# Last projection of an encoder layer: three passes over kept weights, squares summed by TensorE

### What is the reference?

```python
def rms_norm(t, g):
    tf = t.astype(jnp.float32)
    y = tf * lax.rsqrt(jnp.mean(tf * tf, axis=-1, keepdims=True) + RMS_EPS)
    return (y * g.astype(jnp.float32)).astype(t.dtype)

def reference(x, mem, ...):
    # windowed attention and short convolution, gated, projected, added to x
    # memory cross-attention, added to x
        hf = rms_norm(x, g_ffn[l])
        x = x + (jax.nn.silu(hf @ w_gate[l]) * (hf @ w_up[l])) @ w_down[l]
    return rms_norm(x, g_final)
```

### What does the change do?

The second tile's last projection is run in three passes of 512, 256 and 256 tokens (`PASSES`). Its weights come in four pieces of four chunks (512 KB), which stay in their buffers for all three passes; the first tile uses the same four pieces. Every chunk's square is kept in a place of its own (`sqL`), and TensorE adds it to the pass's sum in PSUM by one float32 matmul, three or four chunks after the projection of that chunk (`LAST_PAIRS` is 0, so no pair is added ahead of it). Neither VectorE nor GpSimd adds squares of this projection. The reciprocal root is written to the PSUM bank, where VectorE reads it, and to SBUF, where GpSimd reads it. In the second and third pass the scaling of the pass before is spread over chunks 7 to 14. ScalarE issues half of the third pass's stores.

```diff
-        for p in range(8):
+        for p in range(8 if fg < LASTG else 4):
...
-LAST_RING = SquareRing([(hf, "dve" if c % 2 else "pool") for hf, c in CO], 4, closed=(15,))
+PASSES = ((0, 0, 512), (1, 0, 256), (1, 256, 256))
+FINAL_POOL = ((1, 3, 5, 7, 9, 11, 13, 15), (1, 3, 5, 7, 9, 11, 13, 15), (1, 4, 7, 10, 12, 14))
+LAST_PAIRS = 0
...
+        hF = self.hT.rearrange("p a b c -> p (a b c)").bitcast(F32).rearrange("p (a b) -> p a b", b=HW)
+        self.sqL = (hF, self.view(x, F32, (16, 256)), hF[:, :, 0:256])
...
         if it + 1 < NT:
-            for p in range(8):
+            for p in range(4):
                 w = last_weights(p)
-                for x in range(2):
-                    project([("last", it, 2 * p + x, hf) for hf in range(2)], w, last_h, last_ready, KC=2 * half, k0=2 * half * x)
+                for x in range(4):
+                    project([("last", it, 4 * p + x, hf) for hf in range(2)], w, last_h, last_ready, KC=2 * half, k0=2 * half * x)
                 spent()
-        else:
-            for hf in range(2):
-                for p in range(8):
-                    w = last_weights(p)
-                    for x in range(2):
-                        project([("last", it, 2 * p + x, hf)], w, lambda i, k: last_h(hf, k), lambda i, k: last_ready(hf, k), KC=2 * half, k0=2 * half * x)
-                    spent()
-                    if hf == 1 and p == 0:
-                        token_sums(("RL", 0), ring_parts("last", it, LAST_RING, 0))
-            token_sums(("RL", 1), ring_parts("last", it, LAST_RING, 1))
+            return
+        landed, wl = zip(*[held("down", LASTG, p) for p in range(4)])
+        wl = [w.rearrange("p (k c) -> p k c", c=128) for w in wl]
+        sums = {}
+
+        def sum_last(p, c):
+            hf, lo, n = PASSES[p]
+            if c == 0:
+                sums[p] = take("RL", p)
+                pin("RL", p)
+            if p == 0 and c < 2 * LAST_PAIRS:
+                pe.wait_ge("last pair", c // 2)
+            else:
+                pe.wait_ge("sq", "last", p, c)
+            mm = e.matmul(sums[p][:, 0:n], m.onesF, m.sqL[p][:, c, 0:n], start=c == 0, stop=c == 15)
+            if c == 15:
+                mm.then_inc(*made("RL", p))
+
+        later = {}
+        for p in range(3):
+            for c in range(16):
+                later.setdefault(16 * p + c + (3, 4, 3)[p], []).append((p, c))
+        for s in range(52):
+            p, c = s // 16, s % 16
+            if p < 3:
+                hf, lo, n = PASSES[p]
+                pe.wait_ge(*landed[c // 4])
+                out = take("last", it, c, p)
+                for k in range(2 * half):
+                    pe.wait_ge(*last_ready(hf, k))
+                    mm = e.matmul(out[:, 0:n], wl[c // 4][:, 2 * half * (c % 4) + k, :], last_h(hf, k)[:, lo:lo + n], start=k == 0, stop=k == 2 * half - 1)
+                mm.then_inc(*made("last", it, c, p))
+            for q, cq in later.get(s, ()):
+                sum_last(q, cq)
+        spent(4)
...
+    def last_part(p, c):
+        hf, lo, n = PASSES[p]
+        key = ("last", 1, c, p)
+        x = m.xT[:, hf, c, lo:lo + n]
+        bank = product(*key)
+        dve.wait_ge(*added_before(1, LASTG, hf, c))
+        e.tensor_tensor(x, bank[:, 0:n], x, ALU.add).then_inc(*dve.tick("x3", 1, LASTG, p, c, empties=key))
+
+    def final_part(p, c):
+        hf, lo, n = PASSES[p]
+        if c in FINAL_POOL[p]:
+            return
+        o = m.xT[:, hf, c, lo:lo + n]
+        dve.wait_ge("rstd", "bank fin", p)
+        e.scalar_tensor_tensor(o, o, m.gain(3, c), m.bank(b.bank["RL", p])[:, 0:n], ALU.mult, ALU.mult).then_inc(*dve.tick("final", 1, p, c))
...
         else:
-            for hf in range(2):
+            for p in range(3):
                 for c in range(16):
-                    i = 16 * hf + c
-                    last_add(it, hf, c)
-                    add_squares("last", it, LAST_RING, LAST_RING.after[i], m.sq4)
-                    if hf == 1 and c >= 1:
-                        dve.wait_ge("rstd", it, "fin", 0)
-                        final_chunk(it, 0, c - 1, m.rstd[:, 0, :])
-            final_chunk(it, 0, 15, m.rstd[:, 0, :])
-            add_squares("last", it, LAST_RING, LAST_RING.tail, m.sq4)
-            dve.wait_ge("rstd", it, "fin", 1)
-            for c in range(0, 16, 2):
-                final_chunk(it, 1, c, m.rstd[:, 1, :])
+                    last_part(p, c)
+                    if p and 7 <= c < 15:
+                        final_part(p - 1, 2 * (c - 7))
+            for c in range(16):
+                final_part(2, c)
...
+    def last_root(p):
+        hf, lo, n = PASSES[p]
+        s = m.rstd[:, hf, lo:lo + n]
+        act.wait_ge("eps")
+        bank = product("RL", p)[:, 0:n]
+        e.activation(s, bank, AF.Ln, bias=m.epsb, scale=1.0 / D).then_inc(*act.tick("ln", "last", p))
+        act.wait_ge("ln", "last", p)
+        e.activation(bank, s, AF.Exp, scale=-0.5).then_inc(*act.tick("rstd", "bank fin", p))
+        e.activation(s, s, AF.Exp, scale=-0.5).then_inc(*act.tick("rstd", 1, "fin", p))
+
+    def last_gain(p, c):
+        hf, lo, n = PASSES[p]
+        if c not in FINAL_POOL[p]:
+            return
+        o = m.xT[:, hf, c, lo:lo + n]
+        act.wait_ge("sq", "last", p, c)
+        e.activation(o, o, AF.Copy, scale=m.gain(3, c)).then_inc(*act.tick("fin gain", 1, p, c))
...
-            for hf in range(2):
+            for p in range(3):
+                hf, lo, n = PASSES[p]
                 for c in range(16):
-                    act.wait_ge("x3", it, LASTG, hf, c)
-                    square("last", it, LAST_RING, 16 * hf + c, m.xT[:, hf, c, :], m.sq4)
-                    if hf == 1 and c == 0:
-                        rsqrt(("RL", 0), m.rstd[:, 0, :], product("RL", 0), None, "rstd", it, "fin", 0)
-            rsqrt(("RL", 1), m.rstd[:, 1, :], product("RL", 1), None, "rstd", it, "fin", 1)
+                    if p and c == 3:
+                        last_root(p - 1)
+                    if p and 7 <= c < 15:
+                        last_gain(p - 1, 2 * (c - 7) + 1)
+                    act.wait_ge("x3", it, LASTG, p, c)
+                    if p == 2:
+                        act.wait_ge("mm", "RL", 0)
+                    e.activation(m.sqL[p][:, c, 0:n], m.xT[:, hf, c, lo:lo + n], AF.Square).then_inc(*act.tick("sq", "last", p, c))
+            last_root(2)
+            for c in FINAL_POOL[2]:
+                last_gain(2, c)
             for c in range(1, 16, 2):
-                o = m.xT[:, 1, c, :]
-                e.activation(o, o, AF.Copy, scale=m.gain(3, c)).then_inc(*act.tick("fin gain", it, 1, c))
+                act.wait_ge("final", it, 2, c)
+                landing = act.landed("last out", c // 2, "out", it, 2, c)
+                e.dma_start(out=d.out[2 * it + 1, :, c, 256:512], in_=m.xT[:, 1, c, 256:512]).then_inc(*landing)
...
-                if i < 16 and i % 2:
+                if i < 16 and i % 4 == 3:
                     weights()
                 next_h(i)
         else:
-            for hf in range(2):
-                for c in range(16):
-                    if c % 2:
-                        weights()
-                    add_squares("last", it, LAST_RING, LAST_RING.after[16 * hf + c], m.sq4)
-            add_squares("last", it, LAST_RING, LAST_RING.tail, m.sq4)
-            for c in range(1, 16, 2):
-                o = m.xT[:, 1, c, :]
-                pool.wait_ge("fin gain", it, 1, c)
-                pool.wait_ge("rstd", it, "fin", 1)
-                e.tensor_tensor(o, o, m.rstd[:, 1, :], ALU.mult).then_inc(*pool.tick("final", it, 1, c))
+            for i in range(LAST_PAIRS):
+                pool.wait_ge("sq", "last", 0, 2 * i)
+                pool.wait_ge("sq", "last", 0, 2 * i + 1)
+                a = m.sqL[0][:, 2 * i, :]
+                e.tensor_tensor(a, a, m.sqL[0][:, 2 * i + 1, :], ALU.add).then_inc(*pool.tick("last pair", i))
+            for p in range(3):
+                hf, lo, n = PASSES[p]
+                for c in FINAL_POOL[p]:
+                    o = m.xT[:, hf, c, lo:lo + n]
+                    pool.wait_ge("fin gain", it, p, c)
+                    pool.wait_ge("rstd", it, "fin", p)
+                    e.tensor_tensor(o, o, m.rstd[:, hf, lo:lo + n], ALU.mult).then_inc(*pool.tick("final", it, p, c))
...
-            for hf in range(2):
-                for c in range(16):
-                    out(it, hf, c)
+            for p, (hf, lo, n) in enumerate(PASSES):
+                for c in range(0, 16, 2 if p == 2 else 1):
+                    sp.wait_ge("final", it, p, c)
+                    place = n_out[0] % 8
+                    n_out[0] += 1
+                    landing = sp.landed("out", place, "out", it, p, c)
+                    e.dma_start(out=d.out[2 * it + hf, :, c, lo:lo + n], in_=m.xT[:, hf, c, lo:lo + n]).then_inc(*landing)
```

(22 more changed lines are left out.)

### Where does the old version spend its time?

One profiled execution on the slowest core, in us unless ns is written; L12 is line 12 of the kernel. 1 busy time (PEld: TensorE's weight loads), 2 busy tenths in 40 slices (PEclk: granted clock), 3 DMA queues, 4 the chain that ended last, 5 costly groups with the idle time before them and its releaser, 6 DMA issues.

```text
span 3312.6 us, 50556 instructions; the slowest of 8 cores (3292.9 to 3312.6 us)
## 1 busy us (share of the span) xinstructions
PE 3196.2 (96%) x15419; PEld 1474.2 (45%) x15419; DVE 2113.9 (64%) x3170; ACT 1054.6 (32%) x1974; POOL 1256.5 (38%) x1265
## 2 busy tenths in 40 slices
PE   7999999999999999999999999999999999999995
PEld 4455444444344444444444444444434444444442
DVE  5855555576765756566557656657676665757667
ACT  3234322336422222222313432223552222222223
POOL 4544232243432424243245422324353442424334
PEclk9799999999999999999999999999999999999997
DMA  8645556583355455554693445458435655666655
GB/s 190 102 68 80 84 88 90 90 183 63 65 97 104 93 108 97 101 102 90 122 253 66 67 70 88 83 90 190 72 67 111 125 115 99 119 139 125 133 93 143
DMA packets 118211, 353.22 MB, mean 107 GB/s; under 512 B 13120, under 2 KB 17600, under 8 KB 117952
## 3 DMA queue, kind: packets, MB, share of 16 engines
q0 software_dynamic: 73296, 260.11, 47.9%
q1 hardware_dynamic: 44656, 89.88, 8.5%
HBM read 584.85 MB, written 25.17 MB: 184 GB/s over the span
## 4 chain that ended last, share of the span: by engine, by line
PE 84%; DVE 6%; issue 4%; DMA 2%; POOL 2%; ACT 1%; DVEq 0%; POOLq 0%; ACTq 0%
PE ps L997 61%; PE ps L575 17%; DMA arena<-wp 2%; POOL arena L2212 1%; DVE arena L1544 1%; DVE arena L1658 1%; PE ps L855 1%; PE ps L1029 1%; PE ps L637 1%; PE ps L644 1%; PE ps L628 1%; ACT ps L2056 1%; DVE arena L1108 1%; PE ps L591 1%; PE ps L599 1%
## 5 line engine op out<-in xcount | busy, mean ns | idle before, releaser
L997 PE MATMUL ps<-arena 128*128 128x512 bf16 x10416 | 2258.2, 379 | 22.4 <-ACT ps L2056 12.6
L997 PEld LDWEIGHTS ps<-arena 128*128 128x128 bf16 x10416 | 1014.7, 98 | 1264.6 <-issue 52.8
L2200 POOL DMA_DIRECT2D arena<-wp x508 | 282.5, 556 | 1428.4 <-PE ps L997 1038.0
L575 PE MATMUL ps<-arena 128*128 128x512 bf16 (+1 forms) x2656 | 606.8, 389 | 14.8 <-DVE arena L1119 7.4
L2056 ACT ACTIVATE ps<-ps 128x512 f32<-128x512 f32 x242 | 141.0, 582 | 906.7 <-PE ps L997 814.4
L575 PEld LDWEIGHTS ps<-arena 128*128 128x128 bf16 x2656 | 264.3, 100 | 338.2 <-issue 89.2
L1596 DVE TENSOR_TENSOR ps<-ps,arena 128x512 f32<-128x512 f32 x162 | 112.7, 697 | 402.9 <-PE ps L997 402.8
L2465 POOL TENSOR_TENSOR arena<-arena 128x512 f32<-128x512 f32 x160 | 212.4, 1348 | 177.6 <-ACT arena L2065 98.9
L1537 DVE TENSOR_TENSOR arena<-arena 128x1024 bf16<-128x1024 bf16 (+1 forms) x242 | 257.8, 1084 | 8.5 <-DMA arena<-wp 8.5
L1658 DVE TENSOR_TENSOR arena<-ps,arena 128x512 f32<-128x512 f32 x320 | 209.8, 681 | 68.5 <-PE ps L997 62.6
L1544 DVE TENSOR_TENSOR arena<-arena 128x1024 bf16<-128x1024 bf16 (+1 forms) x242 | 195.1, 824 | 0.0
(11 more groups left out here) (181 smaller groups left out, 2510.0 us busy)
## 6 DMA issues: line engine op xcount, KB each, us to landing
arena<-wp POOLq DMA_DIRECT2D x484, 512.0 KB, 5.9
arena<-xT SPq DMA_DIRECT2D x48, 512.0 KB, 18.9
arena<-xT SPq DMA_DIRECT2D x64, 256.0 KB, 8.2
arena<-kept SPq DMA_DIRECT2D x64, 256.0 KB, 4.5
outT<-arena SPq DMA_DIRECT2D x64, 256.0 KB, 3.9
kept<-arena SPq DMA_DIRECT2D x32, 256.0 KB, 10.3
arena<-wp POOLq DMA_DIRECT2D x24, 256.0 KB, 4.8
arena<-cs SPq DMA_DIRECT2D x4, 576.0 KB, 29.0
```

The costliest lines, as they stand in the source:

```text
L575: mm = e.matmul(out[i][:, 0:N], w[:, k0 + k, :], rhs(i, k), start=k == 0, stop=k == KC - 1)
L997: mm = e.matmul(out, w[:, k, :], m.moving(quad, name, k), start=k == 0 and name in ("M1", "M5"), stop=k == n - 1, skip_group_check=True)
L2200: e.dma_start(out=m.wb[:, i % NBUF, 0:ne], in_=d.wp[PIDX[pieces[i]], :, 0:ne]).then_inc(*event)
```

### How fast was the old version?

| | before |
|---|---|
| time, median of 3 runs | 3302.6 us |
| profiled execution, its own time | 3313.67 us |
| its span in the profile | 3312.6 us (cores from 3292.9 to 3312.6) |
| TensorE busy | 3196.2 us, 96% |
| VectorE busy | 2113.9 us, 64% |
| ScalarE busy | 1054.6 us, 32% |
| GpSimd busy | 1256.5 us, 38% |
| TensorE busy, 3260 to 3280 us | 11.76 us of 20 |
| VectorE busy, 3260 to 3280 us | 18.78 us of 20 |
| TensorE busy, 3300 to 3313 us | 0.00 us of 13 |

### Faster or slower?

Run time stayed within half a per cent, down by 0.48%.

The changed kernel takes 3288.0 us (median of 15 runs) where the kernel before takes 3304.2 us (median of 15). The ratio of the times is 0.9952, with a 95% interval from 0.9939 to 0.9965: about 16 us less, and four times what was forecast.

The account below looks back on a forecast made before the run. The prediction took a serial tail to bound the kernel: TensorE's 60.6 us instead of 56.1 loses 4.5, a tail of 9.2 instead of 17.7 wins 8.5. Net 4 us less: 3298 us, 8 in 10 between 3291 and 3304.

Parts of the forecast that it names:

- the tail: After TensorE's last sum: root, scaling and store for 256 tokens take 9.2 us instead of 17.7, 8.5 us won.
- TensorE's last stretch: Second tile's last projection: TensorE takes 60.6 us instead of 56.1, 4.5 us lost.
- the step that failed: First tile's last projection: its regrouped weights change nothing, as it shows no wait; size 0.
- the 7.0 us called a wait for weights: Second tile's last projection, before the change: a 7.0 us wait for weights that GpSimd issues late, counted as removed.
- the allowance: Second tile's last projection: 4 us for weight loads uncovered by short columns and for VectorE's lag in the second pass.
- The rival that each float32 sum exposes its own weight load: Second tile's last projection: 48 sums each expose 0.26 us, adding 12 us, 3310 us; no chance of its own given.
- The price of a sum: Second tile's last projection: 0.90 us per fp32 sum of 512 columns, 0.45 per 256, together 28.8 us.

### Why was the prediction wrong?

**What came about.** The forecast was 3298 us, 4 us less than before, between 3291 and 3304; the kernel took 3288.0. The 16 us have two causes of about the same size. One is the regrouping of the first tile's weights, 9.0 us: with it undone alone the kernel took 3295.1 us (ratio to before 0.9974 instead of 0.9952), inside the forecast's range, and done alone it gave 0.9973. The other is the tail behind TensorE's last matmul, 8.0 us: 17.7 us became 9.8. (9.0 and 8.0 are means over the eight cores of the profiled executions.) Against the forecast, the first tile makes 9.0 us of the miss, TensorE's last stretch 4.8, and the tail took back 0.5.

**The first tile: the step that failed.** The prediction said that the first tile's regrouped weights change nothing, since its projection shows no wait. The projection indeed shows none. The wait stood behind it: in the kernel before, the second of the pieces with the second tile's value weights came 5.7 us late, and when TensorE went on, the granted clock was 0.50 for 5.1 us, so that the next 48 matmuls took 8.1 us instead of 5.4. GpSimd sends the weights into a ring that has five buffers whatever a piece holds. With eight pieces of 256 KB, the second value-weight piece could be sent only when the seventh of eight was used up, 24.9 us into the projection; with four pieces of 512 KB it goes out when the third of four is used up, 21.5 us in. The larger part is how slowly the pieces then land beside the loads of the residual x. With eight pieces GpSimd sends a 512 KB piece every 3.45 us in the second half of the projection, and on the slowest core these landed in 12.5 to 14.8 us; with four it sends one every 6.9 us from the start, and they landed in 9.7 to 12.1. In a run that kept the four pieces but held the one send back to 25 us, the time from the projection's start to the end of those 48 matmuls grew by only 1.7 us, since the piece then landed in 7.5 to 10.4 us instead of 14.3 to 16.8. So it isn't the moment of the send that makes the landing slow, but what else is on its way. The half-filled ring defers weights: in the 10 us ahead of the projection 0.51 MB of them moved instead of 1.02, and in the 40 us from its start, where the DMA engines are full, 3.54 MB instead of 2.63. How the slow landing divides between these bytes and the loads of x that queue up beside them wasn't separated.

The DMA engines' share of busy time was about 1.0 in both kernels there. The Trainium skill, in "DMA: Bandwidth & Descriptors", section "Queues, rings and completion order", says that each DMA engine takes packets in turn from the queues that have work. The trace agrees as far as it goes: in those 40 us of the kernel before, the queue with the weights took 54.1% of the engines' time and the queue with x 40.8%, side by side.

**TensorE's last stretch: right mechanism, mis-sized term.** The stretch from the first product of the second tile's last projection to TensorE's end was forecast at 60.6 us, 4.5 more than before, from 28.8 us of float32 sums, 27.8 of products and an allowance of 4 for weight loads that short columns leave uncovered and for VectorE's lag. Measured are 56.9 us, 0.3 less than before. (The 56.1 us taken for before started at a row 1.2 us behind the first product; the stretch was 57.3 us on that core. And the 7.0 us called a wait for weights were that piece's time to land, of which TensorE idled 2.1.) The products took 16 x 0.86 + 32 x 0.44 = 27.8 us and the sums 16 x 0.86 + 32 x 0.43 = 27.5 us, so the allowance had to be 1.6 and not 4, and the sums were 1.3 too dear. VectorE didn't lag: it scales 512 columns in 0.74 us with the root in PSUM, and adds 256 in 0.42, while four products and a sum of 256 columns take TensorE 0.87. The rival that each float32 sum exposes its own weight load, with 0.26 us for each, is refuted by the same rows: 96 such loads of 191 ns ran, and the pitch of 0.43 us stayed. In the Trainium skill, "TensorE: Matmul & The Clock Gate", section "Step-by-step: what each phase is for", TensorE's queue may pull a weight load ahead of matmuls in flight, and the trace agrees.

The price of a sum came out nearly right by luck. The prediction took the eight float32 instructions of the kernel before for eight sums, and the 3.74 us of the last four for four sums. They were four sums of two instructions each, and the 3.74 us, two sums, ran at a granted clock of 0.52 after 17 us without work:

```profile
3291.16 3.73 PE L599 MATMUL ps<-arena 128*128 128x512 f32 x4 [17.31 <-DVE arena L1108]
...
3291.16:3294.90 3.74, 3.73 (x4) 1.14 (x4) 0.00 (x0) 0.00 (x0) 0.00 (x0) 0.52 0.25 94
```

So a sum of 512 columns took 1.87 us there, and it takes 0.86 at the full clock: twice the number of instructions and half the clock cancelled.

That the sums are the price of this stretch is shown by the run in which GpSimd added pairs in the first pass: eight fewer sums on TensorE took 6.1 us off the stretch. That VectorE, freed of the squares, is what pays for them is read from the profiles and not shown by a run: VectorE was busy for 46.8 of 57.4 us before and for 33.0 of 56.9 after. The change put 27.5 us of sums onto an engine that had been idle for 21.9 of 57.4 us and had spent 6.2 there on the old sums, and the stretch came out even.

**The tail: right.** It was forecast to go from 17.7 to 9.2 us and went to 9.8. Two of its parts missed in opposite directions: GpSimd's six multiplies take 4.15 us (4.8 forecast), while the last stores take 3.6 instead of 2.3, probably since VectorE and GpSimd now finish scaling within 1 us of each other and 2 MB leave behind them; the tail's rate is 269 GB/s. With a last pass of 512 tokens the tail was 15.4 us, so the narrow pass is worth 5.7 us of the 8.0; TensorE's stretch was 1.1 us shorter there.

### What carries over to other kernels?

A ring of buffers looks ahead by pieces, not by bytes: half-filled pieces halve the lookahead and bunch the sends, and the wait turns up behind the stage that uses them, in the first consumer of the next stage, which is where one has to look. Where the last thing on an engine is followed by work that scales with its width, make that last piece narrow. Work may be moved onto the engine with the most total busy time if that engine idles in the stretch in question.

### What did the runs show of the hardware?

- A float32 matmul of 128x128 by 512 columns takes 0.86 us at the full granted clock, four times a bf16 one (0.215 us); with 256 columns it takes 0.43. Alternating 48 of them with bf16 groups of four left 1.6 us of 56.9 for all changes of weights and waits together.
- The same VectorE instruction, all of its tensors in SBUF, takes 0.74 us for 512 columns while GpSimd is idle and about twice that while GpSimd multiplies. In the tail of the kernel before, VectorE scaled eight chunks in 11.44 us (1.43 each) while GpSimd multiplied eight in 13.06 us (1.63 each):

```profile
3286.21 0.74 DVE L1180 SCALAR_TENSOR_TENSOR arena<-arena 128x512 f32<-128x512 f32 x1
...
3296.49 11.44 DVE L1180 SCALAR_TENSOR_TENSOR arena<-arena 128x512 f32<-128x512 f32 x8 [5.48 <-ACT arena L1770]
...
3297.21 13.06 POOL L2488 TENSOR_TENSOR arena<-arena 128x512 f32<-128x512 f32 x8 [8.67 <-ACT arena L2168]
```

  With the root in PSUM and the same width, VectorE did ten in 6.67 us (0.67 each) and GpSimd six in 7.39 (1.23 each), at the same time. The Trainium skill, "GPSIMD Engine Reference", section "1. Specifications", says that GpSimd shares its SBUF interface with VectorE and contends with instructions that have two SBUF inputs; the trace agrees, for the two engines ran slower together with the root in SBUF than with it in PSUM.
- A wait of 5.7 us costs TensorE more than itself: the 48 matmuls behind it took 8.1 us on that core (granted clock 0.50 for the first 5.1 us) and 7.6 on average, against 5.2 to 5.4 without it. A wait of about 2 us did so on some cores only: with the send held back, the same 48 took 7.1 us behind a wait of 2.0 on one core (granted clock 0.76) and 5.4 behind one of 2.2 on another (1.00).
- At the border of the kernel before, a megabyte in the weights' queue took 1.6 times the DMA engines' time of one in the queue with x: 54.1% of 40 us for 3.54 MB against 40.8% for 4.32 MB.
